# Two-layer encoder with 16 experts: the start of a layer moved into the last expert, a norm that waits for its own gain, and signals started on five engines

## The diff under test

- **Signals.** The start loop is dealt out: each of the five engines starts every fifth signal before its other work. ACT also loads its table for square roots there.
- **Layer 0.** The memory norm has a gain signal of its own (`row_gain_in`), and rows are squared, rooted and normed in pairs (`row_squares`, `row_roots`, `row_norms`). The token rows are loaded from the input itself in three transfers, right behind the second chunk of `w_mem_kv`; POOL's copy into `x_acc` starts when they have landed. The other ten gains are loaded behind the first chunk of z and waited for behind the work on the rows.
- **Memory rows have their own turned tiles** (`memT_hi`, `memT_lo`), so token rows can be turned while the memory products run: tiles 2 and 3 of memory behind groups 0 and 1, token tiles 0 and 1 behind groups 5 and 6. ACT squares the token rows between its copies of the memory products. The groups use the banks in another order, and groups 2 and 3 wait until the last expert's result has left theirs.
- **The end of layer 0.** The memory tiles of layer 1 are loaded when positions 4 and 6 of the last expert have been used, and squared, normed and (two of them) turned between that expert's positions 7 to 11 (`next_mem`, and the same on DVE and PE).
- **To make room for that**, gate and up come in four pairs of 2 MiB (positions 0 and 4, 1 and 5, 2 and 6, 3 and 7; rows of 4 KiB in place of 2 KiB) and `w_down` in four slots as before. A pair can be loaded only when its second position has been used, so nothing is loaded for the next expert behind positions 0 to 3. Before the first expert two pairs come early, in place of five slots.

Where the rows of the program move is shown in three places. Names of tiles are those of the code; what an instruction waits for stands in brackets.

The diff, cut to its core (the lists of ACT and DVE at the start of a layer are left out):

```diff
-MSLOTS = 12
-EARLY = 5
+PAIRS = 4
+EARLY = 2
...
+        memT_hi = take("memT_hi", [P, KD, MT * P], F32R)
+        memT_lo = take("memT_lo", [P, KD, MT * P], F32R)
...
+        mraw = take("mraw", [P, PAIRS, 4, DE])
+        mraw_d = take("mraw_d", [P, 3, SLOT])
...
+        def m_pair(pos):
+            return pos // 2 % 2 * 2 + pos % 2
+        def m_part(pos, wide, down, last):
+            if pos < 8:
+                return wide[:, m_pair(pos), :, pos // 4 * 512:(pos // 4 + 1) * 512]
+            return (last[:] if pos == 11 else down[:, pos - 8, :]).rearrange("p (k n) -> p k n", k=4)
...
+            return bank[(0 if i < MT + 2 else 4) + 2 * (i % 2) + h]
...
+        def row_turned_to(i, hi):
+            if i < MT:
+                return (memT_hi if hi else memT_lo), slice(i * P, (i + 1) * P)
+            return (hT_hi if hi else hT_lo), slice((i - MT) * P, (i - MT + 1) * P)
...
+        def start_signals(eng, n):
+            for s in signals[n::5]:
+                s.start(eng)
...
-                sp.wait_ge(m_used.sem, m_used.at(l, -1))
-                sp.wait_ge(y_done.sem, y_done.at(l, -1))
...
+                sp.wait_ge(m_used.sem, m_used.at(l, 4 - MPOS))
                 for h in range(2):
                     sp.dma_start(xin[:, 2 * h:2 * h + 2, :],
                                  mem_in[2 * h * P:2 * (h + 1) * P, :].rearrange("(t p) n -> p t n", p=P))\
                       .then_inc(xin_in[h].sem, 16)
...
+                sp.wait_ge(m_used.sem, m_used.at(l, 6 - MPOS))
+                load_gain(g_mem[:], "mem_norm_g", row_gain_in[0])
                 load_w(l, 0, kpn(lay(w["w_mem_kv"], l)[:, :, 0:CW]), CW)
-                load_gain(g_n1[:], "norm1_g")
+                load_gain(g_n1[:], "norm1_g", row_gain_in[1])
+                sp.wait_ge(m_used.sem, m_used.at(l, -1))
+                load_w(l, 1, kpn(lay(w["w_mem_kv"], l)[:, :, CW:2 * CW]), CW)
+                sp.wait_ge(y_done.sem, y_done.at(l, -1))
+                for n in range(3):
+                    src = (x_acc if l else x_in)[2 * n * P:2 * (n + 1) * P, :]
+                    sp.dma_start(xin[:, MT + 2 * n:MT + 2 * n + 2, :], src.rearrange("(t p) n -> p t n", p=P))\
+                      .then_inc(xin_in[2 + n].sem, 16)
+                load_z(l, "A", 0)
...
-                    load_gain(t, name)
-                load_w(l, 1, kpn(lay(w["w_mem_kv"], l)[:, :, CW:2 * CW]), CW)
-                sp.wait_ge(s_x0, 16)
-                sp.dma_start(xin[:, MT:, :], x_acc[:, :].rearrange("(t p) n -> p t n", p=P)).then_inc(xin_in[2].sem, 16)
+                    load_gain(t, name, gains_in)
+                load_z(l, "A", 1)
+                sp.wait_ge(mem_mm.sem, mem_mm.at(l, 2 * MT - 1))
+                for t, src in ((cosA, "cosA"), (sinA, "sinA")):
+                    sp.dma_start(t[:], tables[src]).then_inc(tabA_in.sem, 16)
+                load_z(l, "A", 2)
...
+                def load_pair_m(ex, i):
+                    r, c = i % 2 * 512, i // 2 * DE
+                    sp.dma_start(mraw[:, i], kpn(w["w_gate_up"][bass.ds(ex, 1), r:r + 512, c:c + DE]))\
+                      .then_inc(m_in_pair[i].sem, 16)
+                def load_down(ex, i):
+                    r, c = i // 2 * 512, i % 2 * 512
+                    sp.dma_start(m_raw(8 + i), kpn(w["w_down"][bass.ds(ex, 1), r:r + 512, c:c + 512]))\
+                      .then_inc(m_in_down[i].sem, 16)
+                for i in range(EARLY):
+                    load_pair_m(l * NE, i)
...
                 def m_loads(e):
-                    for pos in range(MPOS):
+                    for pos in range(4, MPOS):
                         ex = sp.snap(l * NE + e + 1)
                         sp.wait_ge(m_used.sem, m_used.at(l, e * MPOS + pos))
-                        load_m(ex, pos)
+                        if pos < 8:
+                            load_pair_m(ex, m_pair(pos))
+                        else:
+                            load_down(ex, pos - 8)
...
-            pool.wait_ge(xin_in[1].sem, (LEAD + 1) * 16)
+            pool.wait_ge(xin_in[4].sem, (LEAD + 1) * 16)
...
+            def row_squares(l, n):
+                act.wait_ge(xin_in[n].sem, xin_in[n].at(l, 0))
+                act.sem_inc(passed["act"], 1)
+                for i in (2 * n, 2 * n + 1):
+                    act.activation(xin[:, MT, :] if l and n < 2 else nscr[:], xin[:, i, :], ACT.Square,
+                                   accum_out=row_ss[:, i:i + 1])
                     act.drain()
-                act.activation(row_rt[:, i0:i0 + n], row_ss[:, i0:i0 + n], ACT.Sqrt, bias=eps_t[:, 0:1],
-                               scale=1.0 / D).then_inc(row_root.sem, 1)
+            def row_roots(l, n):
+                i = slice(2 * n, 2 * n + 2)
+                act.activation(row_rt[:, i], row_ss[:, i], ACT.Sqrt, bias=eps_t[:, 0:1], scale=1.0 / D).then_inc(row_root.sem, 1)
+            def mem_copy(l, g):
+                c = g // MT
+                act.wait_ge(mem_mm.sem, mem_mm.at(l, g))
+                act.activation(mkv[:, g % MT, c * CW:(c + 1) * CW], bank[4 + (g + 2) % 4][:, 0:CW], ACT.Copy)\
+                   .then_inc(mem_ev.sem, 1)
...
+            start_signals(act, 2)
+            act.preload_act_table(ACT.Sqrt)
...
+                def next_mem(pos):
+                    if pos in (7, 8):
+                        row_squares(l + 1, pos - 7)
+                    if pos == 8:
+                        row_roots(l + 1, 0)
+                        row_roots(l + 1, 1)
+                    if pos == 9:
+                        hi_gemm(l + 1, 0, 0, m_used, -WSLOTS)
+                    if pos == 10:
+                        row_high(l + 1, 0)
+                        row_high(l + 1, 1)
...
+            def row_norms(l, n):
+                if n in (0, 2):
+                    dve.wait_ge(row_gain_in[n // 2].sem, row_gain_in[n // 2].at(l, 0))
+                dve.wait_ge(row_root.sem, row_root.at(l, n))
+                i = slice(2 * n, 2 * n + 2)
+                dve.reciprocal(row_rt[:, i], row_rt[:, i])
                 dve.drain()
+                for i in (2 * n, 2 * n + 1):
+                    row_norm(l, i)
+            def lo_mem(l):
+                dve.wait_ge(m_used.sem, m_used.at(l, -2))
+                lo_gemm(l, 0, 0)
...
+                        if last and l + 1 < DEPTH and pos in (8, 9):
+                            row_norms(l + 1, pos - 8)
+                        if last and l + 1 < DEPTH and pos == 10:
+                            lo_mem(l + 1)
...
-                for i in range(MT):
-                    row_turn(l, i)
+                if l == 0:
+                    row_turn(l, 0)
+                    row_turn(l, 1)
...
-                        group3(bank[4 + g % 4][:, 0:CW], m, c, CW).then_inc(mem_mm.sem, 1)
-                pe.wait_ge(mem_ev.sem, mem_ev.at(l, 2 * MT - 1))
-                for i in range(2):
-                    row_turn(l, MT + i)
+                        group3(bank[4 + (g + 2) % 4][:, 0:CW], m, c, CW, memT_hi, memT_lo).then_inc(mem_mm.sem, 1)
+                        if g in (0, 1):
+                            row_turn(l, g + 2)
+                        if g in (5, 6):
+                            row_turn(l, MT + g - 5)
...
+                        if last and l + 1 < DEPTH and pos == 10:
+                            row_turn(l + 1, 0)
+                            row_turn(l + 1, 1)
```

More of the change, by code:

```diff
@@ L394, in build @@
         s_out = ctx.enter_context(nc.semaphore("outputs_stored"))
-        gains_in = dma_sig("gains_in", 12)
+        row_gain_in = [dma_sig(f"row_gain_in{i}", 1) for i in range(2)]
+        gains_in = dma_sig("gains_in", 10)
         krope_in = sig("krope_in", 4)
@@ L403, in build @@
         lo_made = sig("lo_made", NCHUNK)
[L404 to L405 removed]
+        xin_in = [dma_sig(f"xin_in{i}", 1) for i in range(5)]
+        row_root = sig("row_root", 5)
         row_normed = sig("row_normed", 10)
@@ L756, in _ @@
         def _(pool):
-            for s in signals:
-                s.start(pool)
+            start_signals(pool, 0)
             pool.memset(ones[:], 1.0)
@@ L1191, in expert @@
                                .then_inc(y_ev.sem, 1)
+                        if last and l + 1 < DEPTH:
+                            next_mem(pos)
                 act.preload_act_table(ACT.Silu)
@@ L1491, in attend @@
                     outputs(u)
+            start_signals(dve, 3)
             dve.wait_ge(s_cst, 1)
             for l in range(DEPTH):
-                dve.wait_ge(gains_in.sem, gains_in.at(l, 11))
+                if l == 0:
+                    row_norms(l, 0)
+                    row_norms(l, 1)
+                    row_low(l, 0)
+                    row_low(l, 1)
+                    lo_mem(l)
+                for i in range(2 if l == 0 else 0, MT):
+                    row_low(l, i)
+                lo_gemm(l, 1, 1)
+                row_norms(l, 2)
+                row_norms(l, 3)
+                lo_gemm(l, 2, 0)
```

(9 more changed lines are left out.)

141 lines of the change are left out of this document (55 added, 86 removed).

## The program it belongs to

```
for l in range(2):
    h = rms_norm(x, norm1_g[l])
    z = h @ w_in[l]
    oa, ob, oc = three self-attentions on slices of z
    kv = rms_norm(mem, mem_norm_g[l]) @ w_mem_kv[l]        # memory_cross_attention
    ox = attention of a slice of z on kv
    merged = sum(sigmoid(gates) * (o @ w_branch[l]))
    x = x + merged @ w_out[l]
    # expert_choice_moe on rms_norm(x, norm2_g[l]); 16 experts, 96 rows each
    gate, idx = lax.top_k(softmax(xt @ w_router).T, cap)
    gu = einsum('ecd,edf->ecf', xt[idx], w_gate_up[l])     # per expert 1024 x 2048
    y = einsum('ecf,efd->ecd', silu(g) * u, w_down[l]) * gate   # per expert 1024 x 1024
    x = x + scatter_add(y, idx)
```

## Baseline

| | |
|---|---|
| median of three runs | 3460.34 us (3455.34 to 3463.63) |
| the profiled execution | 3466.07 us |
| its span, first to last instruction | 3464.3 us |
| PE busy | 3158.9 us (91%) |
| DVE busy | 2097.9 us (61%) |
| ACT busy | 1889.1 us (55%) |
| SP's own DMA queue | 595.19 MB |

### One profiled run, no edit

How to read it: one execution, slowest core, us unless ns; L and a number is a source line. 1 busy time by engine, 2 the same in 40 slices (tenths; PEclk the granted TensorE clock), 3 DMA queues, 4 the chain that set the end, 5 groups by cost and what they waited for, 6 DMA issues and landing times.

```text
span 3464.3 us, 46456 instructions
## 1 busy us (share of the span) xinstructions
PE 3158.9 (91%) x16388; PEld 2402.5 (69%) x16388; DVE 2097.9 (61%) x3010; ACT 1889.1 (55%) x3013; POOL 378.8 (11%) x476
## 2 busy tenths in 40 slices
PE   3998999899999699999959999998999997999997
PEld 3987887677555477777659778777775555777765
DVE  3365455664342788888734655456643337888886
ACT  3357545555212577777642664555551135777775
POOL 0011001111000011111000110111110001111111
PEclk9999999999999899999979999999999998999999
DMA  5112111122623799999852121111226318999997
GB/s 199 57 44 74 49 60 39 50 74 101 236 89 122 254 365 376 370 375 370 314 163 62 54 71 45 45 43 58 79 92 248 136 72 310 375 369 375 370 376 273
DMA packets 340508, 626.42 MB, mean 181 GB/s; under 512 B 16768, under 2 KB 102784, under 8 KB 340256
## 3 DMA queue, kind: packets, MB, share of 16 engines
q1 hardware_dynamic: 332880, 595.19, 48.1%
q0 software_dynamic: 7472, 29.17, 3.4%
HBM read 564.54 MB, written 66.06 MB: 182 GB/s over the span
## 4 chain that ended last, share of the span: by engine, by line
PE 71%; SPq 8%; DVE 7%; ACT 5%; DMA 3%; issue 3%; POOL 1%; DVEq 1%; ACTq 0%; POOLq 0%
PE bank L1760 11%; PE bank L1700 11%; PE bank L1702 10%; PE bank L1701 10%; PE bank L1936 8%; SPq L723 7%; PE bank L1949 5%; PE bank L1792 3%; PE bank L1784 2%; PE bank L1811 2%; PE bank L1812 2%; PE bank L1893 1%; PE bank L1895 1%; POOL PR L776 1%; DMA mraw<-in_w_down_dram 1%
## 5 line engine op out<-in xcount | busy, mean ns | idle before, releaser
L1217 DVE TENSOR_TENSOR mlo<-mraw,whi 128x2048 fp32r<-128x2048 f32 x192 | 439.6, 2290 | 97.1 <-ACT whi L860 96.9
L1217 DVE TENSOR_TENSOR mlo<-mraw,wlo 128x2048 fp32r<-128x2048 f32 x192 | 439.4, 2289 | 48.9 <-ACT wlo L860 47.2
L1701 PE MATMUL bank<-mlo,xsT_hi 128*96 128x512 f32 x1024 | 402.9, 393 | 0.0
L860 ACT ACTIVATE wlo<-mraw 128x2048 fp32r<-128x2048 f32 x192 | 367.3, 1913 | 59.0 <-PE bank L1702 36.0
L860 ACT ACTIVATE whi<-mraw 128x2048 fp32r<-128x2048 f32 x192 | 367.0, 1912 | 50.7 <-PE bank L1702 34.4
L1760 PE MATMUL bank<-hT_lo,whi 128*128 128x512 f32 (+1 forms) x1024 | 383.5, 375 | 0.0
L1760 PE MATMUL bank<-hT_hi,whi 128*128 128x512 f32 (+1 forms) x1024 | 358.7, 350 | 11.6 <-ACT fgs L855 11.6
L776 POOL TENSOR_SCALAR PR<-PR,prec 128x256 f32<-128x256 f32 (+2 forms) x336 | 192.2, 573 | 1529.8 <-DVE prec L1467 1529.8
L1760 PE MATMUL bank<-hT_hi,wlo 128*128 128x512 f32 (+1 forms) x1024 | 351.3, 343 | 0.0
L1700 PE MATMUL bank<-whi,hT_hi 128*128 128x256 f32 (+1 forms) x1088 | 312.0, 287 | 6.8 <-issue 6.8
L1701 PE MATMUL bank<-wlo,hT_hi 128*128 128x256 f32 (+1 forms) x1088 | 309.4, 284 | 0.0
(11 more groups left out here) (247 smaller groups left out, 6584.3 us busy)
## 6 DMA issues: line engine op xcount, KB each, us to landing
mraw<-in_w_gate_up_dram SPq DMA_DIRECT2D x256, 1024.0 KB, 14.1
mraw<-in_w_down_dram SPq DMA_DIRECT2D x128, 1024.0 KB, 15.6
wraw<-in_w_in_dram SPq DMA_DIRECT2D x50, 1024.0 KB, 5.6
G<-g_cols SPq DMA_DIRECT2D x16, 1536.0 KB, 6.4
g_cols<-fgs SPq DMA_DIRECT2D x64, 256.0 KB, 2.0
wdir<-in_w_branch_dram SPq DMA_DIRECT2D x8, 1792.0 KB, 11.2
oT<-o_rows SPq DMA_DIRECT2D x2, 4608.0 KB, 15.0
g_cols<-fgs SPq DMA_DIRECT2D x64, 128.0 KB, 1.7
```

The source lines that it names most:

```text
L860: act.activation(m_hi(pos), m_raw(pos), ACT.Copy).then_inc(hi_made.sem, 1)
L1217: dve.tensor_tensor(m_lo(pos), m_raw(pos), m_hi(pos), ALU.subtract)\
L1701: pe.matmul(out, lhs_hi, rhs_lo, start=False, stop=False)
```

## Forecast, written ahead of the run

Bounds: gain waits at program start, 39.6 us without products at the layer boundary, and PE, later the DMA queue, among experts. -35.7 - 42.1 + 2.5 - 3 = -78.3 from 3466.07 gives 3387.8, less 5.7 makes 3382 us (3364 to 3412).

## Measured

New time over old: 0.9779, so faster.

The changed kernel takes 3387.02 us (median; 3384.26 to 3391.18), against 3461.99 for the kernel before beside it: a ratio of 0.9779, with a 95% interval of 0.9765 to 0.9792. The forecast of 3382 (3364 to 3412), faster, held. In the profiled executions the span went from 3464.3 to 3383.2, by 81.1, where the sum of the forecast said 78.3.

What follows compares the result with a forecast made beforehand.

Steps and rivals of the forecast that it cites:

- SP's start, gain, first product: Program start: SP starts at about 2.7 us, the memory norm's gain lands at 11.9, PE's first product comes at 22.5.
- The milestone: The turn behind the first group of z, at program start: 54.5 us against 90.16, a gain of 35.7.
- The price that I set on the copy in its new place: Program start: POOL's copy into HBM beside loads needed 10 us later, up to 5 us if there were no cover.
- The boundary: Between layers 0 and 1: from last product to the turn behind z's first group 31.9 us against 74.0, -42.1.
- last expert +2.5: Inside layer 0's last expert: two PE turns (1.7) and a wait of about 0.8 before position 11 cost 2.5 us.
- The cover of the token rows: Layer boundary: token rows, behind the scatter, are ready in 18.2 us and wanted at 21.5, leaving 3.3 us.
- The experts: Expert stretch of both layers: longer rows remove late periods, credit 5 us less 2 for margin, so -3.
- The deduction for the round trip: Experts: 2 us taken off the credit because a pair's trip of 33.8 lies only 0.9 under PE's 34.69.
- The queue's need per expert: Experts: DMA time per expert of 35.0 us in place of 36.07, with 4 KiB rows at 410 GB/s.
- the first rival: Experts: pairs' round trip partly sets the pace, +0.3 to +1.3 in 30 periods, 3394 to 3424 us; chance 0.20.
- third rival: Last expert: memory rows come late, ACT held some 8 us, 3390 us; chance 0.09 together with a fourth rival.
- my second rival: Experts: pairs move at 356 GB/s, trip 39.6 us, 4.9 over PE's pace, 3532 us; chance 0.05.

Runs made afterwards that it cites:

- the version with more moved: Changed kernel with five moves at the two starts, among them an earlier memory-norm gain and POOL's copy behind the small tables: 3386.62 us against 3386.14 for the changed kernel beside it.
- the run that puts the copy back: Changed kernel with the ten gains loaded early and all waited for by the first norm, plus POOL's copy started when the memory tiles have landed: 3422.07 us, ratio 0.9873.

## Review

### Why the prediction was right, point by point

- **SP's start, gain, first product: right.** Forecast 2.7, 11.9 and 22.5; measured 2.45, 11.97 and 22.56. The milestone came at 54.19 for 54.5.
- **Its reason was right, but said too little.** "About 25 us go to gains that the first norm doesn't need": they do, and taking the wait away gains them, wherever the copy stands (milestone no later with the copy early). What I didn't see is why the wait was so long: 10.4 without POOL's copy beside those gains, 14.25 more with it. With the 6.7 of the signals and at least 1.9 of the turns, the runs account for 33.2 of the 36.0. The price that I set on the copy in its new place, up to 5 us without cover, was nothing on PE, which doesn't idle from the first product to the milestone. ACT waits 1.43 for the second chunk of z: still 1.31 with the gains moved ahead, gone in the version with more moved, where the copy starts later.
- **The boundary: right.** Wait 2.5 against 2.2, milestone 31.9 against 31.8, last expert +2.5 against +2.4. The 2.4 is partly luck: the last expert before held 0.7 of the queue's lateness (34.76, against 34.03 with pairs), and the work inside it cost 3.1. The cover of the token rows was taken as 3.3 and is about 3.7 (the first tile is normed near 1709.9 and turned at 1713.55). What my sum left out is z's first chunk, which lands at 1713.40, behind the token rows, and is what the version with more moved waits for.
- **The experts: the term was too small.** I credited 5 and took back 2; the late periods gave 2.6 and 3.6. The deduction for the round trip was not due, since its margin was there (1.2 for 0.9). The queue's need per expert was worked out as 35.0; periods of 34.6 to 34.7 on the mean in both layers, in which ACT's wait for pairs shrinks, show that it is below PE's 34.69; 35.0 was too much. The sign that I named for the first rival, ACT waiting for the later pairs, did appear, without its effect: ACT is three positions ahead of PE, and what it waits eats lead.
- **Rivals.** The trip that sets the pace did not come about, but lay 1.2 us away: one position later costs 55 us. Rows half as long cost 31, and there the queue binds first, which my sum for the first rival (+0.3 to +1.3 an expert) did not name. ACT did not wait for the memory rows (third rival): it squared the first at 1676.85 without idling. The Trainium skill's page DMA: Bandwidth & Descriptors, section Where 436 GB/s comes from, names about 358 GB/s, half of 716 for two cores, as what binds loads from HBM, and my second rival took that for this kernel; this program runs on one core, and the slices of the experts show 401 to 430 for 4 KiB rows and 383 to 391 for 2 KiB rows, against it.
- **The sum.** 2.8 us more in the profile than forecast: 3.2 from the experts, 0.8 against it from the two attention stretches, and tenths elsewhere. From the profiled execution to the median I took off 5.7, as before the change; this time the profiled one (3385.00) stands 2.0 below the median (3387.02). That step failed by 7.7, and it is luck that the 2.8 went the other way: 3382 lies 5.0 below the median, which is within what the attention stretches vary.

### What to carry to other kernels

Before a wait on a transfer is blamed, look at what else was in the queues while it moved: more than half of a 25 us wait here belonged to a copy on another engine's queue. But taking the wait away was enough; the copy alone cost next to nothing. When buffers are merged into fewer and larger ones, work out the round trip from last use to next use, and then the queue's need per round: here twelve buffers let a debt build up unseen over a dozen rounds, and with four pairs it fell on each one. An early start is worth only as much as the next thing that can't start earlier, here token rows behind a scatter, and a chunk of weights issued behind them.

### What was not expected of the hardware

- With POOL's copy of 3 MiB in the queues, SP was held for 8.5 us on the issue of one small gain (8.50 before, 8.56 in the run that puts the copy back) and the last gain took 14.07 and 15.09 us to land, against 9.72 without the copy. Loads issued ahead of the copy were slowed as well: with the copy early and the gain's own wait, the gain of the token rows' norm took 20.2 us to land in place of 11.6.
- With four pairs, 31 us of a whole run hang on loading 8 of 12 MiB in rows of 4 KiB or in half-size transfers with rows of 2 KiB: 401 to 430 GB/s against 383 to 391 between dips, neither with a pause in the slices shown.
- The attention stretch of layer 0, the same instructions in all runs, took 1117.4 and 1124.8 us in two profiled executions of one kernel.
